# First layer's output projection: heads scaled on ScalarE, the gate applied on VectorE in one instruction

## The chip, the cores and the metric

The kernel runs on one core of one Trainium2 chip. The metric is the device time of one execution in microseconds (us); the median of a few executions stands for a kernel. One execution was also recorded by the profiler, and all rows below come from that one.

The engines are named as the profile names them: PE is TensorE's matmul, ACT is ScalarE, DVE is VectorE, POOL is GpSimd, SP is SyncE. ACTq is a DMA issued from ACT's queue.

## The reference, cut to what matters

A two-layer streaming encoder on 1152 tokens (1024 of a prompt, 128 of running streams), model width 1024. The first layer mixes tokens with an mLSTM of 8 heads of 128 values, the second with attention; each is followed by a SwiGLU. The change is in the end of the first mixer: each head of `h` is normalised by its own root mean square, weighed with a gain and a gate, and projected.

```python
h = h.transpose(1, 0, 3, 2, 4).reshape(bsz, t, A_HEADS, A_DV)
h = h * lax.rsqrt(jnp.mean(h * h, axis=-1, keepdims=True) + EPS)
h = h.reshape(bsz, t, A_V_WIDTH) * g_head.astype(f32)
h = (h * jax.nn.sigmoid(o.astype(f32))).astype(xn.dtype)
return h @ w_out, c, n, m
```

## The kernel before, in words

The program is a row of stages. The stage of the change is the tag `A3`: the first layer's output projection (`w_out`, a `Linear`), then the SwiGLU and two more projections of the same chain. A later stage, tag `B2`, does the same for the second layer's output projection with the other kind of tile, `gated`, where a tile is multiplied by its gate and nothing else.

`Linear` makes the product of 1152 tokens by 1024 columns in two blocks of 512 columns, and each block in nine tiles of 128 tokens. All matmuls are fp32 in three passes: input and weights are each split into a rounded high part and a low remainder (L676 to L678). The weights' split is POOL's work, in quarters of a block: L63 makes the high part, L641 the low part. PE waits for a quarter only when it comes to it.

The input tiles are made by `Activations`, kind `mlstm`, while the first block of columns runs. For each tile t of 128 tokens by 1024:

- ACT loads two rows of data from its own DMA queue, the head values into `tok` (L255; the profile names the memory `A_raw_b`) and the gate into `b_in` (L256; `A_wide`). There are two slots for each. The loads of tile t+2 stand in `high(t)`, behind tile t's two evictions.
- ACT squares the tile into a scratch tile (L277), DVE sums the squares by head (L326) and turns the sums into means (L327, 128x8), ACT takes the root (L279), DVE the reciprocal (L335). The scratch tile is one for all tiles, so squares and sums of successive tiles alternate.
- The gate is multiplied by the gain: for tiles 0 and 1 by DVE (L324), for the others by POOL (L246, `scale_gates`). In POOL's order tile 2's gate stands between the third and the fourth quarter of the first block's weights, those of tiles 3 to 8 behind the fourth quarter and ahead of the second block's weights.
- `weigh`: DVE runs over the 8 heads, one `scalar_tensor_tensor` of 128x128 for each, tile times reciprocal (one number for each token and head) times gate, in place (L340).
- PE transposes the tile by eight 128x128 matmuls (L381) into two PSUM banks; ACT evicts them as the high part (L287), DVE makes the low part (L350).

DVE adds PE's result to the residual stream (L769) and comes back to the next tile. On each engine the order is that of the code, so a waiting instruction holds all that stands behind it on its engine.

PE's order is: transposes of tiles 0 and 1, matmuls of tile 0, transposes of tile 2, matmuls of tile 1, and so on. ACT's order is: loads of tiles 0 and 1; squares and root of tile 0, of tile 1; then for each t evictions of tile t, loads of tile t+2, squares and root of tile t+2.

Of the kernel before, what the change touches and what calls it, by code (L numbers as in the profile page):

```python
# [7 lines left out]
ACT = mybir.ActivationFunctionType  # L8
ALU = mybir.AluOpType
# [9 lines left out]
NT = T_ALL // P  # L19
# [4 lines left out]
A_H, A_QK, A_V = 8, 64, 128  # L24
# [41 lines left out]
class Chain:  # L66
# [3 lines left out]
    def __init__(self, engine, sem):  # L70
        self.engine, self.sem, self.n, self.base = engine, sem, 0, 0
# [91 lines left out]
def f32(ap):  # L163

    return ap.bitcast(fp32)
# [41 lines left out]
class Activations:  # L207
# [3 lines left out]
    def __init__(self, nc, g, s, xth, xtl, kind, tok, psum, a=None, b=None, gain_row=None, x_arrives=False,  # L211
                 gain=None, b_in=None, junk=None):
        self.x_arrives = x_arrives
        self.g, self.xth, self.xtl, self.kind, self.a, self.b, self.gain_row = g, xth, xtl, kind, a, b, gain_row
        self.tok, self.psum = tok, psum
        self.gain_loaded, self.tile_made = s.sem("x_gain_loaded"), s.sem("tile_made")
        self.transposed, self.high_done, self.low_done = s.sem("transposed"), s.sem("high_done"), s.sem("low_done")
        self.square_done, self.mean_done, self.root_done, self.chain_sem = (s.sem(n) for n in ("x_square", "x_mean", "x_root", "x_chain"))
        if kind != "gated":
            self.gain = s.sb("x_gain", [P, D]) if gain is None else gain  # L220
        if kind == "norm":
            self.ss, self.rms = s.sb("x_ss", [P, NT]), s.sb("x_rms", [P, NT])
        else:
            self.b_in = s.sb("b_in", [P, self.SLOTS, D]) if b_in is None else b_in
            self.a_loaded = [s.sem(f"a_loaded{i}") for i in range(self.SLOTS)]
            self.b_loaded = [s.sem(f"b_loaded{i}") for i in range(self.SLOTS)]
            self.b_scaled = s.sem("b_scaled")
        if kind == "mlstm":
            self.junk = s.sb("junk", [P, D]) if junk is None else junk
            self.ss, self.rms = s.sb("h_ss", [P, self.SLOTS, A_H]), s.sb("h_rms", [P, self.SLOTS, A_H])  # L230

# [26 lines left out]
    def root(self, act, t):  # L258

        if self.kind == "gated" or t >= NT:  # L260
            return
        k = t % self.SLOTS
        if self.kind == "norm":
            if self.x_arrives:
                if t + X_AHEAD < NT:
                    act.dma_start(self.g.x[:, t + X_AHEAD, :], self.g.x_tile(t + X_AHEAD)).then_inc(self.g.x_loaded[t + X_AHEAD], 16)
                act.wait_ge(self.g.x_loaded[t], 16)
            if t >= self.SLOTS:
                act.wait_ge(self.transposed, 2 * (t - self.SLOTS) + 2)
            act.activation(self.tok[:, k, :], self.g.x[:, t, :], ACT.Square, accum_out=self.ss[:, t:t + 1]).then_inc(self.square_done, 1)  # L270
            act.wait_ge(self.mean_done, t + 1)
            act.activation(self.rms[:, t:t + 1], self.ss[:, t:t + 1], ACT.Sqrt).then_inc(self.root_done, 1)
            return
        act.wait_ge(self.a_loaded[k], t // self.SLOTS * 16 + 16)
        if t:
            act.wait_ge(self.mean_done, t)
        act.activation(self.junk[:, :], self.tok[:, k, :], ACT.Square).then_inc(self.square_done, 1)  # L277
        act.wait_ge(self.mean_done, t + 1)
        act.activation(self.rms[:, k], self.ss[:, k], ACT.Sqrt).then_inc(self.root_done, 1)  # L279

    def high(self, act, t):

        if t >= NT:
            return
        for q in range(2):
            act.wait_ge(self.transposed, 2 * t + q + 1)
            act.activation(self.xth[:, 4 * q:4 * q + 4, t * P:(t + 1) * P],  # L287
                           self.psum[q][:, :].rearrange("p (c n) -> p c n", n=P), ACT.Copy).then_inc(self.high_done, 1)
        self.load(act, t + self.SLOTS)
        self.root(act, t + self.SLOTS)  # L290

    def make(self, dve, c, t):

        if t >= NT:
            return
        k = t % self.SLOTS
        tile = self.tok[:, k, :]
        if self.kind == "norm":
            dve.wait_ge(self.square_done, t + 1)
            dve.tensor_scalar(self.ss[:, t:t + 1], self.ss[:, t:t + 1], 1.0 / D, EPS, ALU.mult, ALU.add).then_inc(self.mean_done, 1)  # L300
            dve.wait_ge(self.root_done, t + 1)
            c.link(dve.reciprocal(self.rms[:, t:t + 1], self.rms[:, t:t + 1]))
            if t == 0:
                dve.wait_ge(self.gain_loaded, 16)
            dve.scalar_tensor_tensor(tile, self.g.x[:, t, :], self.rms[:, t:t + 1], self.gain[:, :],
                                     ALU.mult, ALU.mult).then_inc(self.tile_made, 1)
            return
        if self.kind == "gated":
            dve.wait_ge(self.a_loaded[k], t // self.SLOTS * 16 + 16)
            dve.wait_ge(self.b_loaded[k], t // self.SLOTS * 16 + 16)  # L310
            dve.tensor_tensor(tile, tile, self.b_in[:, k, :], ALU.mult).then_inc(self.tile_made, 1)
            return
        self.mean(dve, c, t)
        self.weigh(dve, c, t)

    def mean(self, dve, c, t):

# [8 lines left out]
        c.link(dve.tensor_reduce(self.ss[:, k], self.junk[:, :].rearrange(self.HV, v=A_V), axis=AX.X, op=ALU.add))  # L326
        dve.tensor_scalar(self.ss[:, k], self.ss[:, k], 1.0 / A_V, EPS, ALU.mult, ALU.add).then_inc(self.mean_done, 1)  # L327

    def weigh(self, dve, c, t):

        if t >= NT:
            return
        k = t % self.SLOTS
        dve.wait_ge(self.root_done, t + 1)
        c.link(dve.reciprocal(self.rms[:, k], self.rms[:, k]))  # L335
        if t >= self.SLOTS:
            dve.wait_ge(self.b_scaled, t - self.SLOTS + 1)
        for h in range(A_H):
            cols = slice(h * A_V, (h + 1) * A_V)
            ins = dve.scalar_tensor_tensor(self.tok[:, k, cols], self.tok[:, k, cols], self.rms[:, k, h:h + 1], self.b_in[:, k, cols], ALU.mult, ALU.mult)  # L340
        ins.then_inc(self.tile_made, 1)

    def low(self, dve, c, t):

        if t >= NT:
            return
        for q in range(2):
            dve.wait_ge(self.high_done, 2 * t + q + 1)
            cs, ts = slice(4 * q, 4 * q + 4), slice(t * P, (t + 1) * P)
            dve.tensor_tensor(self.xtl[:, cs, ts], self.psum[q][:, :].rearrange("p (c n) -> p c n", n=P),  # L350
                              f32(self.xth[:, cs, ts]), ALU.subtract).then_inc(self.low_done, 1)
        if self.kind == "mlstm" and t == 0:
            self.weigh(dve, c, 1)
        self.make(dve, c, t + self.SLOTS)

    def start_act(self, act):
# [5 lines left out]
    def start_dve(self, dve, c):  # L362
        if self.kind == "mlstm":
            self.mean(dve, c, 0)
            self.weigh(dve, c, 0)
            self.mean(dve, c, 1)
            return
        for t in range(self.SLOTS):
            self.make(dve, c, t)
# [1974 lines left out]
def fox_prompt(nc, g, q_d, k_prompt, v_prompt, ncp_d, o_d, cache_k):  # L2344
# [57 lines left out]
    with Scope(nc, "fprompt") as s:  # L2402
# [33 lines left out]
        with nc.Block() as block:  # L2436
# [95 lines left out]
            def _(pe):  # L2532
# [112 lines left out]
                for j in range(B_PAIRS):  # L2645
                    for bt in range(BATCHES):
                        for half in range(2):
                            ahead(j, 4 * bt + 4 + 2 * half)
                            ahead(j, 4 * bt + 5 + 2 * half)
                            if half == 0:  # L2650
                                if bt == 0 and j:
                                    turn_out(j - 1, 1)
                                if bt in SUMS_BATCH:
                                    turn_out(j, SUMS_BATCH[bt])
                            fill(fillers(j, 2 * bt + half))
                        weigh(j, bt)
# [146 lines left out]
def fox_running(nc, g, q_d, cache_k, cache_v, k_sample, v_sample, half_d, o_d):  # L2803
# [8 lines left out]
    with Scope(nc, "frun") as s:  # L2812
# [27 lines left out]
        with nc.Block() as block:  # L2840
# [45 lines left out]
            def _(pe):  # L2886
# [70 lines left out]
                def stream(i, slot):  # L2957

                    more = exists(i + 1)
                    scores(i, slot, 0)  # L2960
                    if more:
                        turn_k(i + 1, 1 - slot, 0)
                    scores(i, slot, 1)
                    if more:
                        turn_k(i + 1, 1 - slot, JH)
                    turn(i, 0)
                    turn(i, 1)
                    weigh(i, slot, 0)
                    weigh(i, slot, 1)
# [251 lines left out]
```

## Time and profile before

| | us |
|---|---|
| median of 3 runs | 3272.67 |
| lowest and highest of them | 3268.12, 3275.17 |
| the profiled execution, time | 3275.03 |
| the profiled execution, span of its trace | 3273.4 |
| PE busy | 3048.2 (93%) |
| DVE busy | 1403.6 (43%) |
| ACT busy | 816.8 (25%) |
| POOL busy | 1497.3 (46%) |

PE is busy 93% of the span, so the time is PE's work and what PE waits for. The stage of the change lies between about 496 and 660 us of the span. Times in the rows are us from the span's start.

### The profile page before, as it was taken

The page shows a single profiled execution, that of the slowest core. Times are in us where ns is not written, and L with a number is a line of the kernel's source. Part 1 is how long each engine was busy: PE and PEld are TensorE (multiplying, and loading weights), DVE is VectorE, ACT ScalarE, POOL GpSimd, SP SyncE. Part 2 cuts the span into 40 slices and gives each one's busy share as a digit, 9 for nine tenths or more (in the row PEclk, how much of TensorE's full clock was granted, in tenths as well). Part 3 has the DMA queues.
Part 4 walks back from the last instruction along what each step waited for, and adds up shares of the span by engine and source line. Part 5 has one row for each costly group of instructions (what it writes and reads, how often), then busy time and mean ns, then how long its engine had stood idle before and what let it go on. Part 6 is the DMA issues. An engine that isn't in the chain of part 4 may idle for free. (4 is left out here: it accounts for less than half of the span.)

```text
span 3273.4 us, 41209 instructions
## 1 busy us (share of the span) xinstructions
PE 3048.2 (93%) x16234; PEld 2497.3 (76%) x16234; DVE 1403.6 (43%) x2175; ACT 816.8 (25%) x1542; POOL 1497.3 (46%) x1019
## 2 busy tenths in 40 slices
PE   7999975899999999999999789997699999999999
PEld 6787854698888888888788566665478888888887
DVE  3013537563333356664152165532347333324564
ACT  3113322232333310031111134443214223331100
POOL 4322323447777643433233046660152767765332
PEclk9999987899999999999999879998899999999999
DMA  4325445222222252222222143317542122124321
GB/s 139 102 72 152 133 137 163 96 67 94 68 70 78 72 207 82 80 61 93 83 74 84 51 111 92 88 34 274 188 169 85 61 94 81 62 76 174 116 82 58
DMA packets 223735, 335.60 MB, mean 103 GB/s; under 512 B 37509, under 2 KB 143337, under 8 KB 223545
## 3 DMA queue, kind: packets, MB, share of 16 engines
q1 hardware_dynamic: 188936, 266.11, 25.5%
q10 hardware_dynamic: 32688, 61.62, 5.2%
q0 software_dynamic: 1920, 5.24, 0.4%
q8 instruction: 131, 2.15, 0.3%
q14 instruction: 60, 0.48, 0.1%
HBM read 239.06 MB, written 85.87 MB: 99 GB/s over the span
## 5 line engine op out<-in xcount | busy, mean ns | idle before, releaser
L2498 POOL TENSOR_TENSOR fprompt_acc<-fprompt_acc,fprompt_prob 128x512 f32<-128x512 f32 (+3 forms) x160 | 152.4, 952 | 60.7 <-ACT fprompt_prob L2684 44.8
L1464 DVE TENSOR_TENSOR g_x<-B_bank,g_x 128x512 f32<-128x512 f32 x180 | 123.3, 690 | 115.0 <-PE B_bank L1257 114.9
L63 POOL TENSOR_TENSOR A_w1h<-A_raw_a,g_one 128x1024 fp32r<-128x1024 f32 (+1 forms) x33 | 74.2, 2250 | 200.8 <-PE A_bank L678 110.4
L1464 DVE TENSOR_TENSOR g_x<-A_bank,g_x 128x512 f32<-128x512 f32 x180 | 123.0, 689 | 85.4 <-PE A_bank L1257 85.4
L676 PE MATMUL A_bank<-A_w,A_xth 128*128 128x512 f32 x360 | 143.5, 399 | 1.3 <-DVE A_wide L783 1.3
L678 PE MATMUL A_bank<-A_w,A_xtl 128*128 128x512 f32 x360 | 141.9, 394 | 0.0
L677 PE MATMUL A_bank<-A_w,A_xth 128*128 128x512 f32 x360 | 141.7, 394 | 0.0
L676 PE MATMUL A_bank<-A_w1h,A_xth 128*128 128x512 f32 x360 | 141.2, 392 | 0.0
L678 PE MATMUL A_bank<-A_w1h,A_xtl 128*128 128x512 f32 x360 | 140.2, 389 | 0.0
L677 PE MATMUL A_bank<-A_w1l,A_xth 128*128 128x512 f32 x360 | 140.1, 389 | 0.0
L2684 ACT ACTIVATE fprompt_prob<-fprompt_scores 128x512 f32<-128x512 f32 (+1 forms) x192 | 88.6, 490 | 150.2 <-PE fprompt_scores L2591 79.3
L63 POOL TENSOR_TENSOR A_w<-A_raw_a,g_one 128x1024 fp32r<-128x1024 f32 (+2 forms) x25 | 49.3, 1972 | 154.5 <-DMA A_raw_a<-in_w_qg_b_dram 48.7
L2740 DVE TENSOR_REDUCE fprompt_mx<-fprompt_turn 128x1 f32<-128x512 f32 (+1 forms) x192 | 97.3, 552 | 48.6 <-PE fprompt_turn L2570 40.6
L858 PE MATMUL mprompt_gate<-g_og_w,AX_xth 128*128 128x256 f32 x288 | 89.7, 312 | 5.9 <-PEq L124 4.1
L1176 PE MATMUL B_bank<-B_xth,B_w 128*128 128x512 f32 x240 | 94.5, 394 | 0.0
L1176 PE MATMUL A_bank<-A_xth,A_w 128*128 128x512 f32 x240 | 94.5, 394 | 0.0
L1178 PE MATMUL B_bank<-B_xtl,B_w 128*128 128x512 f32 x240 | 93.5, 390 | 0.0
L1178 PE MATMUL A_bank<-A_xtl,A_w 128*128 128x512 f32 x240 | 93.5, 390 | 0.0
L1177 PE MATMUL A_bank<-A_xth,A_w 128*128 128x512 f32 x240 | 93.4, 389 | 0.0
L1177 PE MATMUL B_bank<-B_xth,B_w 128*128 128x512 f32 x240 | 93.4, 389 | 0.0
L2568 PE MATMUL fprompt_turn<-fprompt_kx,fprompt_qx 128*128 128x512 f32 (+1 forms) x192 | 71.3, 434 | 20.1 <-DVE fprompt_qy L2732 6.9
L859 PE MATMUL mprompt_gate<-g_og_w,AX_xth 128*128 128x256 f32 x288 | 82.6, 287 | 0.0
(678 smaller groups left out, 9257.9 us busy)
## 6 DMA issues: line engine op xcount, KB each, us to landing
frun_v<-in_cache_v_dram SPq DMA_DIRECT2D x8, 2048.0 KB, 8.9
A_hidden_in<-hidden SPq DMA_DIRECT2D x10, 1152.0 KB, 5.3
B_hidden_in<-hidden SPq DMA_DIRECT2D x10, 1152.0 KB, 5.4
A_raw_b<-in_w_gu_dram SPq DMA_DIRECT2D x11, 1024.0 KB, 5.1
B_raw_b<-in_w_gu_dram SPq DMA_DIRECT2D x11, 1024.0 KB, 5.1
A_raw_a<-in_w_gu_dram SPq DMA_DIRECT2D x10, 1024.0 KB, 5.1
hidden<-A_wide SPq DMA_DIRECT2D x40, 256.0 KB, 2.1
B_raw_a<-in_w_gu_dram SPq DMA_DIRECT2D x10, 1024.0 KB, 5.2
```

The costliest lines, as they stand in the source:

```text
L63: return pool.tensor_tensor(out, in_, ones, ALU.mult)
L676: pe.matmul(bank[:, :], self.mem.xth[:, k, xs], self.wh[par][:, k], start=(k == 0), stop=False)
L677: pe.matmul(bank[:, :], self.mem.xth[:, k, xs], self.wl[par][:, k], start=False, stop=False)
L678: ins = pe.matmul(bank[:, :], self.mem.xtl[:, k, xs], self.wh[par][:, k], start=False, stop=(k == KC - 1))
L858: pe.matmul(self.to(u), self.xth[:, k, xs], self.wh[b % 2][:, k], start=(k == 0), stop=False)
L1176: pe.matmul(bank[:, :], h, self.xh[a][:, k], start=(k == 0), stop=False)
L1177: pe.matmul(bank[:, :], l, self.xh[a][:, k], start=False, stop=False)
L1178: ins = pe.matmul(bank[:, :], h, self.xl[a][:, k], start=False, stop=(k == self.HALF - 1))
L1464: dve.tensor_tensor(xs, self.mem.bank[self.Y_BANKS[u % len(self.Y_BANKS)]][:, :], xs, ALU.add).then_inc(self.added, 1)
L2498: pool.tensor_tensor(to, to, new, ALU.add).then_inc(summed, 1)
L2684: act.activation(prob[:, count % PROBS, at:CB], ps[e][:, at:CB], ACT.Exp).then_inc(exp_done, 1)
L2740: dve.tensor_reduce(mx[:, e, a // CB, qt:qt + 1], bank(j, ("max", e, n))[:, 0:b - a], axis=AX.X, op=ALU.max).then_inc(max_done, 1)
```

## The change

For each tile, ACT now multiplies the 8 heads of 128x128 by their reciprocal, in place (`ACT.Copy` with a scale of one number for each token), behind the root. It waits for the reciprocal with a new semaphore (`inverse_done`) and tells DVE with another (`scaled`). DVE then multiplies the tile of 128x1024 by the gate in one `tensor_tensor`. The old `weigh` is cut into `invert` (the reciprocal) and `weigh` (the product). For tile 1 the reciprocal is moved ahead of the low parts of tile 0; its product stays behind them. DMAs, PE and POOL have the instructions that they had.

```diff
@@ root(act, t) @@
         act.wait_ge(self.mean_done, t + 1)
         act.activation(self.rms[:, k], self.ss[:, k], ACT.Sqrt).then_inc(self.root_done, 1)
+        act.wait_ge(self.inverse_done, t + 1)
+        for h in range(A_H):
+            cols = slice(h * A_V, (h + 1) * A_V)
+            ins = act.activation(self.tok[:, k, cols], self.tok[:, k, cols], ACT.Copy, scale=self.rms[:, k, h:h + 1])
+        ins.then_inc(self.scaled, 1)
@@ make(dve, c, t) @@
         self.mean(dve, c, t)
-        self.weigh(dve, c, t)
+        self.invert(dve, t)
+        self.weigh(dve, t)
...
-    def weigh(self, dve, c, t):
+    def invert(self, dve, t):
...
         dve.wait_ge(self.root_done, t + 1)
-        c.link(dve.reciprocal(self.rms[:, k], self.rms[:, k]))
+        dve.reciprocal(self.rms[:, k], self.rms[:, k]).then_inc(self.inverse_done, 1)
+
+    def weigh(self, dve, t):
...
         if t >= self.SLOTS:
             dve.wait_ge(self.b_scaled, t - self.SLOTS + 1)
-        for h in range(A_H):
-            cols = slice(h * A_V, (h + 1) * A_V)
-            ins = dve.scalar_tensor_tensor(self.tok[:, k, cols], self.tok[:, k, cols], self.rms[:, k, h:h + 1], self.b_in[:, k, cols], ALU.mult, ALU.mult)
-        ins.then_inc(self.tile_made, 1)
+        dve.wait_ge(self.scaled, t + 1)
+        dve.tensor_tensor(self.tok[:, k, :], self.tok[:, k, :], self.b_in[:, k, :], ALU.mult).then_inc(self.tile_made, 1)
@@ start_dve(dve, c) @@
         if self.kind == "mlstm":
             self.mean(dve, c, 0)
-            self.weigh(dve, c, 0)
+            self.invert(dve, 0)
+            self.weigh(dve, 0)
             self.mean(dve, c, 1)
+            self.invert(dve, 1)
             return
```

ACT's queue in the middle of the first block, before: the root of a tile, the two evictions of the tile made before it, the two loads of the next tile, its squares, its root. The tile is `A3_raw_b`, the reciprocals are `A3_h_rms`.

```order
L279 ACTIVATE A3_h_rms<-A3_h_ss 128x8
L287 ACTIVATE A3_xth<-A3_bank6 128x4x128
L287 ACTIVATE A3_xth<-A3_bank7 128x4x128
L255 DMA A3_raw_b<-mlstm_h 128x1024
L256 DMA A3_wide<-qkvo 128x1024
L277 ACTIVATE A3_tok<-A3_raw_b 128x1024
```

The same place of the changed kernel:

```order
L280 ACTIVATE A3_h_rms<-A3_h_ss 128x8
L284 ACTIVATE A3_raw_b<-A3_raw_b,A3_h_rms 128x128 x8
L293 ACTIVATE A3_xth<-A3_bank6 128x4x128
L293 ACTIVATE A3_xth<-A3_bank7 128x4x128
L256 DMA A3_raw_b<-mlstm_h 128x1024
L257 DMA A3_wide<-qkvo 128x1024
L278 ACTIVATE A3_tok<-A3_raw_b 128x1024
```

The eight scales stand ahead of the two evictions and of the next tile's loads.

DVE at the start of the first block, before: mean, reciprocal and heads of tile 0, then the gain and the mean of tile 1, the low parts of tile 0, then the reciprocal and the heads of tile 1.

```order
L327 TENSOR_SCALAR A3_h_ss<-A3_h_ss 128x8
L335 RECIPROCAL A3_h_rms<-A3_h_rms 128x8
L340 SCALAR_TENSOR_TENSOR A3_raw_b<-A3_raw_b,A3_h_rms,A3_wide 128x128 x8
L324 TENSOR_TENSOR A3_wide<-A3_wide,A3_gain 128x1024
L326 TENSOR_REDUCE A3_h_ss<-A3_tok 128x8
L327 TENSOR_SCALAR A3_h_ss<-A3_h_ss 128x8
L350 TENSOR_TENSOR A3_xtl<-A3_bank6,A3_xth 128x4x128
L350 TENSOR_TENSOR A3_xtl<-A3_bank7,A3_xth 128x4x128
L335 RECIPROCAL A3_h_rms<-A3_h_rms 128x8
L340 SCALAR_TENSOR_TENSOR A3_raw_b<-A3_raw_b,A3_h_rms,A3_wide 128x128 x8
```

The same place of the changed kernel:

```order
L334 TENSOR_SCALAR A3_h_ss<-A3_h_ss 128x8
L342 RECIPROCAL A3_h_rms<-A3_h_rms 128x8
L352 TENSOR_TENSOR A3_raw_b<-A3_raw_b,A3_wide 128x1024
L331 TENSOR_TENSOR A3_wide<-A3_wide,A3_gain 128x1024
L333 TENSOR_REDUCE A3_h_ss<-A3_tok 128x8
L334 TENSOR_SCALAR A3_h_ss<-A3_h_ss 128x8
L342 RECIPROCAL A3_h_rms<-A3_h_rms 128x8
L361 TENSOR_TENSOR A3_xtl<-A3_bank6,A3_xth 128x4x128
L361 TENSOR_TENSOR A3_xtl<-A3_bank7,A3_xth 128x4x128
L352 TENSOR_TENSOR A3_raw_b<-A3_raw_b,A3_wide 128x1024
```

Eight instructions have become one in both places, and tile 1's reciprocal stands ahead of tile 0's low parts.

## Rows read from the trace of the kernel before

**Rows 1.** Busy time of the engines in two stretches (columns in the first row).

```profile
core 0: us, PE busy (x) PEld busy (x) DVE busy (x) ACT busy (x) POOL busy (x), PEclk, DMA share, GB/s
580.00:590.00 10.00, 0.46 (x3) 0.03 (x1) 10.00 (x5) 0.00 (x0) 9.84 (x5) 0.67 0.33 105
620.00:640.00 20.00, 20.00 (x102) 16.85 (x101) 10.28 (x17) 6.02 (x13) 11.48 (x9) 1.00 0.20 79
```

**Rows 2.** PE's timeline (start, us, line, xcount, idle before and releaser), some transposes.

```profile
526.47 1.97 PE L381 MATMUL A_bank<-g_ident,A_raw_b 128*128 128x128 f32 x8 [5.01 <-DVE A_raw_b L340]
...
538.38 1.50 PE L381 MATMUL A_bank<-g_ident,A_raw_b 128*128 128x128 f32 x8 [2.64 <-DVE A_xtl L350]
...
596.03 1.94 PE L381 MATMUL A_bank<-g_ident,A_raw_b 128*128 128x128 f32 x8 [15.57 <-DVE A_xtl L350]
```

**Rows 3.** DVE's timeline, the heads of tiles 0, 2 and 8 and what follows.

```profile
507.99 11.44 DVE L340 SCALAR_TENSOR_TENSOR A_raw_b<-A_raw_b,A_h_rms,A_wide 128x128 f32<-128x128 f32 x8
...
529.96 7.67 DVE L340 SCALAR_TENSOR_TENSOR A_raw_b<-A_raw_b,A_h_rms,A_wide 128x128 f32<-128x128 f32 x8
...
577.85 16.83 DVE L340 SCALAR_TENSOR_TENSOR A_raw_b<-A_raw_b,A_h_rms,A_wide 128x128 f32<-128x128 f32 x8
594.61 0.68 DVE L769 TENSOR_TENSOR g_x<-A_bank,g_x 128x512 f32<-128x512 f32 x1
595.21 1.27 DVE L350 TENSOR_TENSOR A_xtl<-A_bank,A_xth 128x512 fp32r<-128x512 f32 x2
```

**Rows 4.** Timeline of one tile's loop in mid-block, from load to load, on ACT.

```profile
547.70 0.33 ACTq L255 DMA_DIRECT2D A_raw_b<-mlstm_h  x1
...
551.29 1.06 ACT L277 ACTIVATE A_tok<-A_raw_b 128x1024 f32<-128x1024 f32 x1 [2.41 <-DMA A_raw_b<-mlstm_h]
...
555.05 0.33 ACTq L255 DMA_DIRECT2D A_raw_b<-mlstm_h  x1
```

**Rows 5.** The same loop on DVE, and POOL's work in it.

```profile
552.38 1.22 DVE L326 TENSOR_REDUCE A_h_ss<-A_tok 128x8 f32<-128x1024 f32 x1 [0.22 <-ACT A_tok L277]
553.64 1.37 DVE L327 TENSOR_SCALAR A_h_ss<-A_h_ss 128x8 f32<-128x8 f32 x1
555.28 0.20 DVE L335 RECIPROCAL A_h_rms<-A_h_rms 128x8 f32<-128x8 f32 x1 [0.28 <-ACT A_h_rms L279]
555.52 2.19 DVE L340 SCALAR_TENSOR_TENSOR A_raw_b<-A_raw_b,A_h_rms,A_wide 128x128 f32<-128x128 f32 x8
...
552.60 2.38 POOL L246 TENSOR_TENSOR A_wide<-A_wide,A_gain 128x1024 f32<-128x1024 f32 x1 [4.97 <-DMA A_wide<-qkvo]
```

**Rows 6.** The second layer's single gate product: min/median/max in ns; POOL meanwhile.

```profile
L311 DVE TENSOR_TENSOR B_raw_b<-B_raw_b,B_wide x9: 1225/1585/3105, 2371.6 to 2425.9; 128x1024 f32<-128x1024 f32 x9
...
2373.44 2.87 POOL L63 TENSOR_TENSOR B_w<-B_raw_a,g_one 128x1024 fp32r<-128x1024 f32 x1
```

**Rows 7.** ACT's groups by shape: xcount, busy us, mean ns, idle before.

```profile
L872 ACT ACTIVATE mprompt_og_stage<-mprompt_og_stage,mprompt_og_half 128x256 f32<-128x256 f32 x36 | 18.4, 510 | 1.2
...
L2684 ACT ACTIVATE fprompt_prob<-fprompt_scores 128x256 f32<-128x256 f32 x32 | 11.2, 382 | 27.8 <-PE fprompt_scores L2593 27.6
...
L2684 ACT ACTIVATE fprompt_prob<-fprompt_scores 128x128 f32<-128x128 f32 x32 | 8.9, 277 | 7.3 <-PE fprompt_scores L2593 5.2
```

**Rows 8.** ACT's timeline where a load stands behind six evictions (attention stage).

```profile
1914.91 1.20 ACT L2668 ACTIVATE fprompt_kx<-fprompt_turn 64x512 fp32r<-64x512 f32 x2 [0.25 <-PE fprompt_turn L2553]
1915.79 0.38 ACTq L2710 DMA_DIRECT2D B_run_k<-in_cache_k_dram  x1
1916.13 1.19 ACT L2668 ACTIVATE fprompt_qx<-fprompt_turn 64x512 fp32r<-64x512 f32 x2
1917.35 1.19 ACT L2668 ACTIVATE fprompt_kx<-fprompt_turn 64x512 fp32r<-64x512 f32 x2
```

**Rows 9.** Timelines of ACT (tile 2's load) and POOL (a weight's low part).

```profile
522.08 0.33 ACTq L255 DMA_DIRECT2D A_raw_b<-mlstm_h  x1
...
516.16 2.34 POOL L641 TENSOR_TENSOR A_w<-A_raw_a,A_w 128x1024 fp32r<-128x1024 f32 x1
```

More of the change, by code:

```diff
@@ L228, in __init__ @@
         if kind == "mlstm":
+            self.inverse_done, self.scaled = s.sem("x_inverse"), s.sem("x_scaled")
             self.junk = s.sb("junk", [P, D]) if junk is None else junk
@@ L334, in weigh @@
         dve.wait_ge(self.root_done, t + 1)
-        c.link(dve.reciprocal(self.rms[:, k], self.rms[:, k]))
+        dve.reciprocal(self.rms[:, k], self.rms[:, k]).then_inc(self.inverse_done, 1)
+    def weigh(self, dve, t):
+        if t >= NT:
+            return
+        k = t % self.SLOTS
         if t >= self.SLOTS:
             dve.wait_ge(self.b_scaled, t - self.SLOTS + 1)
-        for h in range(A_H):
-            cols = slice(h * A_V, (h + 1) * A_V)
-            ins = dve.scalar_tensor_tensor(self.tok[:, k, cols], self.tok[:, k, cols], self.rms[:, k, h:h + 1], self.b_in[:, k, cols], ALU.mult, ALU.mult)
-        ins.then_inc(self.tile_made, 1)
+        dve.wait_ge(self.scaled, t + 1)
+        dve.tensor_tensor(self.tok[:, k, :], self.tok[:, k, :], self.b_in[:, k, :], ALU.mult).then_inc(self.tile_made, 1)
     def low(self, dve, c, t):
@@ L352, in low @@
         if self.kind == "mlstm" and t == 0:
-            self.weigh(dve, c, 1)
+            self.weigh(dve, 1)
         self.make(dve, c, t + self.SLOTS)
```

## The prediction

> **What bounds the kernel now.** I read the engines' shares first. PE is busy for 93% of the span, so a change off PE counts only where PE stands still. In the SwiGLU behind the changed stage PE is busy for all of 20.00 us [rows 1]; a delay or a gain at the projection's end is not absorbed there and moves the end of the program. So I looked for PE's pauses in the projection, in PE's timeline [rows 2], and asked of each what ended it. The largest is 15.57 us ahead of the transposes of tile 8, ended by DVE's low part; then 5.01 us ahead of tile 1's, ended by DVE's heads, and 2.64 us ahead of tile 2's.
>
> DVE's timeline tells why [rows 3]. The 8 heads of a tile take 2.19 us in mid-block [rows 5], but 11.44 us for tile 0, 7.67 us for tile 2 and 16.83 us for tile 8. In the stretch from 580 to 590 us DVE and POOL are busy 10.00 and 9.84 us of 10 while PE has 0.46 [rows 1]: POOL splits weights there, in instructions of about 2.3 us [rows 9]. 16.83 us for 8 heads is 2.1 us a head, one of POOL's instructions for each. So a DVE instruction with two inputs in SBUF gets its turn when POOL ends one, and heads of 128 columns pay this turn eight times in a tile. The low part behind them (595.21) is late for that reason alone, and PE with it.
>
> In mid-block there is a second limit, a loop on ACT [rows 4, 5]. From a tile's load to the squares it takes 3.59 us (547.70 to 551.29), to the sums 1.09 us (552.38), to the end of the means 2.63 us (555.01; L327 sits out POOL's gate of 552.60 to 554.98), and 0.04 us later the root has started and the next load goes out: 7.35 us a tile. The heads are not in this loop; DVE does them while the load is under way.
>
> **What the change does, part by part.**
>
> *The heads on DVE.* Nine times 8 instructions become nine times one of 128x1024. The nearest row is the second layer's projection, where this very product stands: 1.23 us alone, 3.10 us at worst beside POOL's weights, and POOL's L63 beside it took 2.87 us [rows 6], so the product waits for at most one of POOL's instructions and POOL then for it. I take 2.4 us where POOL is busy (bounds 1.23 and 3.10), 1.23 us where it is not.
>
> *The heads on ACT.* No row shows a 128x128 copy in SBUF with a scale read from memory. From below: 0.28 us, the 128x128 exponential. From above: L872 has such an operand and 256 columns at 0.51 us, less the 0.105 us between the two sizes of L2684 (0.382 and 0.277), so 0.405 us [rows 7]. Run one behind the other, 8 take 2.2 to 3.2 us; I take 2.6 us, pitch 0.30. This stands in front of the product, on the tile's own path.
>
> The Trainium skill speaks against such a move: "ScalarE: Activation LUTs", Rules for kernel authors, wants multiplications on VectorE. For the instruction alone the trace agrees, 2.19 us on DVE against my 2.6; by that rule alone the last tile's path would grow by 2.6 + 1.23 - 2.19 = 1.6 us and the kernel be slower by as much (the third rival). What the rule leaves out is the turn beside POOL, 16.83 - 2.19 = 14.6 us at tile 8.
>
> *The new wait.* Behind the root ACT now waits for the reciprocal. Queued behind that wait are the scales, the two evictions of the tile before and the next tile's two loads. The loads are what matters: they start the loop. The reciprocal starts 0.23 us after the load's present time (555.05 to 555.28), and the scales can start where the heads start now, 0.24 us later. So the loop grows by 0.47 us plus d, the time for which the load is still held once the scales may start: 7.82 + d.
>
> How long is d? The load must pass 8 scales and 2 evictions. Today it goes out with two evictions still ahead of it. In the attention stage a load went out at 1915.79, while the second eviction of six ran and four more had yet to start [rows 8]. So ACT's queue lets a load out at least four instructions early; then the load goes at the sixth of the ten, five pitches of 0.30 to 0.40, d = 1.5 to 2.0. The lower bound is 0. I take 0.6, nearer to the row of today than to the bound, since nothing in rows 8 shows that four is the limit.
>
> The Trainium skill gives ScalarE's queue a depth of 8 ("Advanced Engine Details and Errata", Engine Queue Depths); by it, as an estimate, the load would go at the second scale, d = 0.3, and the sum below would be 2 us better. No run here shows that depth.
>
> *The start.* Scales of tile 0 from 507.99 to 510.6, its product ends at about 513.0 instead of 519.43. The way from there to tile 2's load took 2.65 us (519.43 to 522.08 [rows 3, 9]); now DVE's gain product and means of tile 1 fall among POOL's last instructions, which end at 518.50 [rows 9]. Bounds for the root are 514.5 (nothing waits) and 520 (everything does, and POOL is delayed by the products); I take 518.3. Scales of tile 1 then start at 518.8, the load of tile 2 goes at 518.8 + d. From a load to the heads of its tile it took 7.88 us (522.08 to 529.96), so tile 2's scales start at 526.7 + d. Most of the 6.4 us gained at tile 0 is thus lost: ACT must scale tile 1 before it evicts tile 0, and POOL's turns now fall on tile 1.
>
> *Mid-block.* Tiles 3 to 8 follow at 7.82 + d each: tile 8's scales start at 526.7 + d + 6 x (7.82 + d) = 573.6 + 7d. With d = 0.6 that is 577.8, what it was before (577.85): what the start and tile 2 gain, the longer loop eats. POOL's gates and the second block's weights hang on the same loads and keep their place. PE works behind the tiles; its results are wanted by DVE's residual sum two tiles later, so it doesn't reach back into the loop.
>
> *The end.* Tile 8: scales 2.6 us, product 2.4 us among POOL's weights, DVE free at 577.8 + 5.0 = 582.8 instead of 594.61. In general it is 573.6 + 7d + 5.0 - 594.61 = 7d - 16.0 us. Residual sum, low part, transposes and PE's last two tiles follow as now. **The sum is -11.8 us.** POOL's weights are delayed by the one product; PE comes to the second block two tiles later, which covers that.
>
> That the reciprocal of tile 1 moved ahead costs nothing: DVE waited for tile 0's eviction there.
>
> **Rivals.**
>
> *The queue is short (d from 1.4 to 2.3).* If ACT's queue holds no more than rows 8 show, d is 1.5 to 2.0, tile 8's scales start at 584 to 588, and the change is worth -5.5 to -2.0 us: 3267 to 3271. For it: the row shows four, not more. Against: the load in that row went out during an eviction, not with the start of one, so something else may have held it.
>
> *ACT becomes the bound, and it is slower than before.* If the load goes out only when all scales and both evictions have started, d is 8 x 0.30 + 0.5 = 2.9, and 3.7 with a pitch of 0.40. Then 7d - 16.0 is +4.3 to +9.9 us: 3277 to 3283. It decides from d = 2.3 on. For it: the evictions stand behind the scales in ACT's order, and the load behind the evictions. Against: rows 4 and 8 both show a load ahead of evictions that had not started.
>
> *The turn is lost all the same.* If the one product at tile 8 waited for the whole row of POOL's weights, it would end as the heads do, and only the longer path is left, 2.6 + 1.23 - 2.19 = 1.6 us: 3274. Against: the longest product in rows 6 is 3.10 us, beside POOL's weights.
>
> **How the numbers follow.** The profiled execution took 3275.03 us (span 3273.4), the median is 3272.67, 2.4 us less; the sum is a difference within the span and I take it from the median: 3272.67 - 11.8 = 3261. Chances: the forecast with d up to 1.3: 0.70. The short queue: 0.17. ACT as the bound: 0.08, of which 0.06 is slower by over 0.2%. The lost turn: 0.05. A difference of 0.2% (6.5 us) is about what a measurement of this kernel can tell from no change. Faster by more needs d below 1.36: 0.72 with a part of the neighbouring case. Within: 0.22. Slower: 0.06. The range: d = 0 gives -16.0, scales and product of tile 8 at their lower bounds (2.2 and 1.23 us) another -1.6, so 3255; at the other end d = 2.0 gives -2.0, 3270.5. I give 3255 to 3270.
>
> **What would show each step.** In the changed kernel: at tile 8 one product of 1.2 to 3.1 us and PE's pause ahead of the last transposes down from 15.57 to some 3 us; 8 scales of 0.3 to 0.4 us each; from load to load 8.1 to 8.8 us in mid-block, with the load 0.3 to 1 us behind the first scale; the first transposes of tile 1 at about 524.5 instead of 526.47; and 12 us less at the end of the first block, kept to the end of the program. The forecast is wrong if the load goes out only behind the last scale, if the product waits for more than one of POOL's instructions, or if a scale takes over 0.5 us.

## The result and the profile after

The changed kernel takes 3256.7 us (median of 6 executions) against 3272.85 us (median of 6) before. The ratio is 0.9943, 95% interval 0.9932 to 0.9955; it leaves out one disturbed execution of 7600.58 us that the median still counts, and puts the kernel at 3254.2 us, 18.6 us faster (14.7 to 22.3). Forecast were 11.8 us and a range from 3255 up: the direction and the cause came true, the size was too small, and the low end of the range lies 0.8 us above what the ratio gives.

The profiled execution has a span of 3254.1 us. PE's timeline, same columns as in [rows 2], shows the transposes of tiles 1, 2, 3, 7 and 8:

```profile
524.68 1.97 PE L394 MATMUL A_bank<-g_ident,A_raw_b 128*128 128x128 f32 x8 [8.99 <-DVE A_raw_b L352]
...
533.43 1.04 PE L394 MATMUL A_bank<-g_ident,A_raw_b 128*128 128x128 f32 x8
...
540.80 1.16 PE L394 MATMUL A_bank<-g_ident,A_raw_b 128*128 128x128 f32 x8 [0.85 <-DVE A_xtl L361]
...
572.01 1.16 PE L394 MATMUL A_bank<-g_ident,A_raw_b 128*128 128x128 f32 x8 [1.17 <-DVE A_xtl L361]
...
581.26 1.94 PE L394 MATMUL A_bank<-g_ident,A_raw_b 128*128 128x128 f32 x8 [2.63 <-DVE A_xtl L361]
```

The pause of 15.57 us ahead of tile 8 is down to 2.63 us, and that of 2.64 us ahead of tile 2 is gone. The one ahead of tile 1 grew from 5.01 to 8.99 us, although its transposes start 1.79 us earlier: tile 0's start 5.77 us earlier (519.49 to 513.72), and most of that is lost on tile 1, as forecast. Ahead of each of tiles 3 to 7 PE now pauses 0.85 to 1.24 us, where it paused before only ahead of tiles 6 and 7 (0.92 and 0.58): the loop on ACT is longer now. Tile 8's transposes start 14.77 us earlier (596.03 to 581.26).

DVE's timeline shows the products of tiles 0, 2 and 8 where the heads of [rows 3] stood, and what follows tile 8; the last row is the residual sum of tile 8, where the first block ends:

```profile
511.32 2.34 DVE L352 TENSOR_TENSOR A_raw_b<-A_raw_b,A_wide 128x1024 f32<-128x1024 f32 x1 [2.51 <-ACT A_raw_b L284]
...
529.94 2.32 DVE L352 TENSOR_TENSOR A_raw_b<-A_raw_b,A_wide 128x1024 f32<-128x1024 f32 x1 [2.59 <-ACT A_raw_b L284]
...
577.61 2.31 DVE L352 TENSOR_TENSOR A_raw_b<-A_raw_b,A_wide 128x1024 f32<-128x1024 f32 x1 [2.59 <-ACT A_raw_b L284]
579.84 0.68 DVE L782 TENSOR_TENSOR g_x<-A_bank,g_x 128x512 f32<-128x512 f32 x1
580.44 1.27 DVE L361 TENSOR_TENSOR A_xtl<-A_bank,A_xth 128x512 fp32r<-128x512 f32 x2
...
594.71 0.69 DVE L782 TENSOR_TENSOR g_x<-A_bank,g_x 128x512 f32<-128x512 f32 x1 [4.75 <-PE A_bank L691]
```

11.44, 7.67 and 16.83 us have become 2.34, 2.32 and 2.31. POOL's timeline beside the last of them:

```profile
574.47 1.90 POOL L63 TENSOR_TENSOR A_w1h<-A_raw_a,g_one 128x1024 fp32r<-128x1024 f32 x1
576.44 2.40 POOL L654 TENSOR_TENSOR A_w1l<-A_raw_a,A_w1h 128x1024 fp32r<-128x1024 f32 x1
578.80 2.87 POOL L63 TENSOR_TENSOR A_w1h<-A_raw_a,g_one 128x1024 fp32r<-128x1024 f32 x1
```

The product was ready at 577.61, in the midst of POOL's L654. It ended at 579.92, 1.08 us after POOL's instruction (578.84), and POOL's next took 2.87 us instead of 1.90: one turn, paid once by each.

ACT's timeline in mid-block, as in [rows 4]:

```profile
543.35 0.40 ACT L284 ACTIVATE A_raw_b<-A_raw_b,A_h_rms 128x128 f32<-128x128 f32 x1 [0.27 <-DVE A_h_rms L342]
543.39 0.33 ACTq L256 DMA_DIRECT2D A_raw_b<-mlstm_h  x1
543.66 0.39 ACT L284 ACTIVATE A_raw_b<-A_raw_b,A_h_rms 128x128 f32<-128x128 f32 x1
...
543.96 1.85 ACT L284 ACTIVATE A_raw_b<-A_raw_b,A_h_rms 128x128 f32<-128x128 f32 x6
545.71 1.06 ACT L293 ACTIVATE A_xth<-A_bank 128x512 fp32r<-128x512 f32 x2
...
551.25 0.33 ACTq L256 DMA_DIRECT2D A_raw_b<-mlstm_h  x1
```

The load goes out at 543.39, 0.04 us behind the start of the first scale, with seven scales and two evictions still ahead of it. That is d: 0.04 us where I had put 0.6. From load to load it is 7.86 us, against 7.35 in [rows 4]. A scale takes 0.40 us at a pitch of 0.31 (0.30 was estimated).

To compare executions I cut each span in three, for this kernel and for all the experiments: from the first load of the changed stage to the residual sum of tile 8 (the end of the first block), from there to the last store of the second layer's gate (DMA L732, `fox_out_gate`), and from there to the first load of the second layer's output projection (the attention).

| kernel | first block | to the end of the chain | attention | median, us |
|---|---|---|---|---|
| before | 113.6 | 1246.6 | 507.2 | 3272.85 |
| changed | 97.6 | 1246.6 | 503.4 | 3256.7 |
| changed, again (e1) | 96.5 | 1246.6 | 500.7 | 3254.03 |
| eight products (e2) | 117.5 | 1246.5 | 500.9 | 3277.27 |
| weights wait (e3) | 96.4 | 1246.9 | 500.7 | 3249.26 |
| loads first (e4) | 97.4 | 1246.5 | 502.6 | 3258.48 |
| load late (e5) | 116.6 | 1246.6 | 504.4 | 3276.33 |
| two passes (e6) | 96.7 | 1246.5 | 507.5 | 3251.46 |
| two passes, weights wait (e7) | 91.7 | 1246.9 | 504.7 | 3251.34 |
| changed, weights wait (e8) | 95.3 | 1246.8 | 500.5 | 3250.94 |

The first three columns are of one profiled execution each. The first block is 16.0 us shorter; what is gained there is neither lost nor added to in the 1246.6 us behind it. The attention, where nothing was changed, takes 500.5 to 507.5 us, with no order by kernel. The difference lies in PE's own busy time there: 412.3 and 413.3 us in the two long ones (before and e6), 406.3 and 405.6 in two short ones (e1 and e8); why is not shown. That scatter hides differences of some 5 us in a time of the whole, so verdicts on small differences below are read from the first block.

### The profile page after: what moved, and what is told of

The parts are those of the page before. It is cut to its first block and busy times, and to the rows that moved or that the text cites. A ratio compares the mean times of both kernels' runs of the same rounds, so it can differ in the third digit from the quotient of the medians.

```text
span 3254.1 us, 41218 instructions
## 1 busy us (share of the span) xinstructions
PE 3042.7 (94%) x16234; PEld 2494.4 (77%) x16234; DVE 1368.9 (42%) x2112; ACT 839.3 (26%) x1614; POOL 1502.6 (46%) x1019
## 5 line engine op out<-in xcount | busy, mean ns | idle before, releaser
L63 POOL TENSOR_TENSOR A_w1h<-A_raw_a,g_one 128x1024 fp32r<-128x1024 f32 (+1 forms) x33 | 75.4, 2286 | 201.0 <-PE A_bank L691 110.5
L1477 DVE TENSOR_TENSOR g_x<-A_bank,g_x 128x512 f32<-128x512 f32 x180 | 123.0, 689 | 85.4 <-PE A_bank L1270 85.3
L63 POOL TENSOR_TENSOR A_w<-A_raw_a,g_one 128x1024 fp32r<-128x1024 f32 (+2 forms) x25 | 50.4, 2017 | 142.8 <-DMA A_raw_a<-in_w_qg_b_dram 48.5
```

The source lines that it names most:

```text
L63: return pool.tensor_tensor(out, in_, ones, ALU.mult)
L1477: dve.tensor_tensor(xs, self.mem.bank[self.Y_BANKS[u % len(self.Y_BANKS)]][:, :], xs, ALU.add).then_inc(self.added, 1)
```

## The experiments

**e1, the changed kernel once more.** No edit. Is the rest of the span's 19.3 us, beyond the 16.0 of the first block, the change's?

> The changed kernel as it is, once more, against the kernel before. Theory (the load goes out 0.04 us behind the first scale, so the last tile is ready 14.8 us earlier): the first block of columns ends some 15.4 us earlier in the trace, and every run of it repeats that. The further 4 us of the span that the first comparison showed lie in the attention stages, 1880 to 2350 us, and are scatter: in this profile the attention takes another time. Median 3254 to 3259 us. Rival (the further 4 us belong to the change): the attention stages are again 4 us shorter than in the kernel before, median 3252 to 3255.

Measured: 3254.03 us, ratio 0.995 (0.9936 to 0.9964), so 16.4 us (11.8 to 20.9); first block 96.5 us, attention 500.7. By itself that does not decide: the attention is again shorter than before's 507.2, as the rival has it, and the median lies just where the two forecasts overlap. What decides is the table. The attention differs by 2.7 us between two executions of one kernel; e2 below has 500.9 us with a first block slower than before, and e6 has 507.5 with a fast one. So a short attention does not come with the change, and the change is worth the 16 to 17 us of the first block.

**e2, the gate head by head.** ScalarE scales as in the changed kernel; only the number of VectorE's instructions goes back to eight.

```diff
-        dve.tensor_tensor(self.tok[:, k, :], self.tok[:, k, :], self.b_in[:, k, :], ALU.mult).then_inc(self.tile_made, 1)
+        for h in range(A_H):
+            cols = slice(h * A_V, (h + 1) * A_V)
+            ins = dve.tensor_tensor(self.tok[:, k, cols], self.tok[:, k, cols], self.b_in[:, k, cols], ALU.mult)
+        ins.then_inc(self.tile_made, 1)
```

> ScalarE scales as in the changed kernel, but VectorE multiplies by the gate head by head, eight products of 128x128 for each tile. Theory (each VectorE instruction with two SBUF inputs waits for the end of one of GpSimd's instructions): the eight products of tile 8 take 14 to 17 us beside GpSimd's weights, those of tile 0 some 9 to 11 us, TensorE's pause ahead of the last transposes is about 14 us again, and the kernel is at 3271 to 3276 us, no better than before. Rival (the change helps because it takes instructions and time from VectorE): the eight products cost only the fixed part of seven more instructions, 1 us a tile, and the kernel is at 3256 to 3260 us.

Measured: 3277.27 us, ratio 1.0019 (1.0007 to 1.003), 6.2 us slower than before; first block 117.5 us. DVE's timeline, tile 0, a tile of mid-block, and tile 8:

```profile
509.61 8.81 DVE L354 TENSOR_TENSOR A_raw_b<-A_raw_b,A_wide 128x128 f32<-128x128 f32 x8 [2.51 <-ACT A_raw_b L284]
...
545.79 1.71 DVE L354 TENSOR_TENSOR A_raw_b<-A_raw_b,A_wide 128x128 f32<-128x128 f32 x8 [2.59 <-ACT A_raw_b L284]
...
585.35 12.15 DVE L354 TENSOR_TENSOR A_raw_b<-A_raw_b,A_wide 128x128 f32<-128x128 f32 x8 [2.59 <-ACT A_raw_b L284]
```

The same eight products take 1.71 us alone and 12.15 us beside POOL's weights. It ends at 597.50, just behind the end of an instruction of POOL's at 597.36 (`595.42 1.94 POOL L63`): the six of POOL's instructions that ended in between were paid one by one. It is less than the 14 to 17 us expected because two of the eight products got in without a wait, 0.28 us each; the other six took 1.4 to 2.4 us. PE's pause ahead of the last transposes is 11.70 us, where some 14 were expected, and the time is 1 us above the 3271 to 3276 forecast. With the turns back, the whole gain is gone and the longer path and loop remain. So ScalarE's help alone is a loss here; the gain is the one instruction in place of eight.

**e3, no change at all but POOL's weights later.** The kernel before, with one wait more in `Linear.pool`:

```diff
+            if b == 1 and self.own and self.own.kind == "mlstm":
+                pool.wait_ge(self.own.tile_made, NT)
             for h in range(self.QUARTERS):
```

> The kernel before with one wait more: GpSimd begins the weights of the second block only when VectorE has weighed tile 8; VectorE runs its eight heads as before, ScalarE scales nothing. Theory (the turn beside GpSimd is the cost): the heads of tile 8 take 2.2 us instead of 16.83, the last transposes start at about 581.5 instead of 596.03, GpSimd ends its weights at about 597.5, soon enough for the second block, and the kernel is at 3257 to 3260 us without any of the change. Tiles 0 and 2 keep their 11 and 8 us. Rival (what the change gains comes from the work that ScalarE took over): the kernel stays at 3270 to 3275 us.

Measured: 3249.26 us, ratio 0.9939 (0.9923 to 0.9955); first block 96.4 us, with ScalarE untouched. DVE's and POOL's timelines (heads of tiles 0, 2 and 8; then POOL's first weight of the second block):

```profile
506.14 11.45 DVE L340 SCALAR_TENSOR_TENSOR A_raw_b<-A_raw_b,A_h_rms,A_wide 128x128 f32<-128x128 f32 x8
...
528.04 7.62 DVE L340 SCALAR_TENSOR_TENSOR A_raw_b<-A_raw_b,A_h_rms,A_wide 128x128 f32<-128x128 f32 x8
...
575.35 2.19 DVE L340 SCALAR_TENSOR_TENSOR A_raw_b<-A_raw_b,A_h_rms,A_wide 128x128 f32<-128x128 f32 x8
...
577.62 1.89 POOL L63 TENSOR_TENSOR A_w1h<-A_raw_a,g_one 128x1024 fp32r<-128x1024 f32 x1 [2.81 <-DVE A_raw_b L340]
```

The heads of tile 8 take 2.19 us when POOL is still; tiles 0 and 2, where POOL works on, keep their 11.45 and 7.62. The time is 8 us below the 3257 to 3260 expected. In the first block, 17.2 us shorter where 14.5 were reckoned, PE's last two tiles also ran faster (from the last transposes to the residual sum of tile 8, 12.1 us against 14.1 before); the rest is of the size of the attention's scatter and is not traced to a cause. All of the change's gain is to be had without it, by a wait that keeps two engines apart for 2 us.

**e4, loads and evictions ahead of the scales.** In the changed kernel's `high`, the scales of tile t+1 move behind the loads of tile t+2 (cut here: they leave `root` for a function `scale` of their own, and `root` keeps those of tile 0):

```diff
...
         self.load(act, t + self.SLOTS)
+        self.scale(act, t + 1)
         self.root(act, t + self.SLOTS)
```

> The changed kernel with ScalarE's order turned: behind the root of a tile come the evictions of the tile before and the next tile's loads, and then the wait for the reciprocal and the scales. Theory (the loop from load to load is what the new wait made longer, 7.85 us against 7.35): the loop falls back to 7.35 to 7.45 us, the scales of a tile come 0.6 us later behind the evictions, and the last transposes start 2 to 3 us earlier than in the changed kernel; 3251 to 3255 us. Rival (mid-block is set by TensorE or by GpSimd's gates): the loop stays at 7.8 us or more and the time is that of the changed kernel or 1 us more.

Measured: 3258.48 us, ratio 0.9964 (0.9952 to 0.9976), above the 3251 to 3255 expected; first block 97.4 us. The theory fell: the load does go out at once, but the loop is 8.0 us. Counted from the stage's first load, the last transposes start 85.3 us on, against 84.2 and 84.4 in the changed kernel. ACT's and DVE's timelines of one round:

```profile
548.53 0.33 ACTq L256 DMA_DIRECT2D A_raw_b<-mlstm_h  x1
548.64 0.58 ACT L301 ACTIVATE A_xth<-A_bank 128x512 fp32r<-128x512 f32 x1
...
549.59 2.44 ACT L292 ACTIVATE A_raw_b<-A_raw_b,A_h_rms 128x128 f32<-128x128 f32 x8
552.25 1.06 ACT L278 ACTIVATE A_tok<-A_raw_b 128x1024 f32<-128x1024 f32 x1 [0.22 <-DMA A_raw_b<-mlstm_h]
556.53 0.21 ACT L280 ACTIVATE A_h_rms<-A_h_ss 128x8 f32<-128x8 f32 x1 [3.21 <-DVE A_h_ss L343]
556.54 0.33 ACTq L256 DMA_DIRECT2D A_raw_b<-mlstm_h  x1
...
552.14 1.23 DVE L361 TENSOR_TENSOR A_raw_b<-A_raw_b,A_wide 128x1024 f32<-128x1024 f32 x1 [3.17 <-ACT A_raw_b L292]
553.28 0.68 DVE L791 TENSOR_TENSOR g_x<-A_bank,g_x 128x512 f32<-128x512 f32 x1
553.88 1.28 DVE L370 TENSOR_TENSOR A_xtl<-A_bank,A_xth 128x512 fp32r<-128x512 f32 x2
555.08 1.21 DVE L342 TENSOR_REDUCE A_h_ss<-A_tok 128x8 f32<-128x1024 f32 x1
```

Squares (552.25) wait 0.22 us for the load, and DVE's sums (555.08) start right behind its low part, without idle time. The round runs through the work itself: evictions and scales (548.64 to 552.0), product, residual sum, low part and sums on DVE (552.14 to 556.3), the root, evictions again. The load was the limit of mid-block by a little only; a second loop of 8.0 us stands behind it. The rival named PE or POOL for that and is wrong too: it is ACT and DVE taking turns, tied by the scales.

**e5, the load held until the scales are done.** The opposite edit in `load`:

```diff
             act.wait_ge(self.transposed, 2 * (t - self.SLOTS) + 2)
+            if self.kind == "mlstm":
+                act.wait_ge(self.scaled, t)
```

> The changed kernel, but the next tile's two loads also wait until ScalarE has scaled the tile (d of the prediction from 0.04 to about 2.5 us). Theory (the end of the first block moves by 7d): from load to load 10.2 to 10.4 us instead of 7.85, the last transposes start 16 to 18 us later than in the changed kernel, at 597 to 599 us of the span, and the kernel is at 3269 to 3274 us, the whole gain gone. Rival (mid-block has slack, the loads are early enough either way): the loop stays under 8.5 us and the kernel within 4 us of the changed one.

Measured: 3276.33 us, ratio 1.0014 (1.0004 to 1.0024), 4.6 us slower than before and 2 us above the 3269 to 3274 expected; first block 116.6 us. ACT's timeline:

```profile
548.80 2.45 ACT L286 ACTIVATE A_raw_b<-A_raw_b,A_h_rms 128x128 f32<-128x128 f32 x8 [0.27 <-DVE A_h_rms L344]
...
551.34 0.33 ACTq L258 DMA_DIRECT2D A_raw_b<-mlstm_h  x1
...
559.09 2.45 ACT L286 ACTIVATE A_raw_b<-A_raw_b,A_h_rms 128x128 f32<-128x128 f32 x8 [0.27 <-DVE A_h_rms L344]
...
561.63 0.33 ACTq L258 DMA_DIRECT2D A_raw_b<-mlstm_h  x1
```

d is 2.54 us (548.80 to 551.34), the loop 10.29 us, and the first block is 19.0 us longer than in the changed kernel; 7 x (2.54 - 0.04) = 17.5 was the term for it. Counted from the stage's first load, the last transposes start 17.8 us later (101.9 against 84.2); the other 1.2 us are PE's last two tiles (596.33 to 611.01 us, against 581.26 to 594.71). So seven times d is right as a rule, and the rival in which the change ends slower than before is what happens when the queue does not run ahead. That ACT let the load pass nine waiting instructions is what the change lives by.

**e6, two products on VectorE.** The kernel before, ScalarE untouched, `weigh` in two passes:

```diff
-        for h in range(A_H):
-            cols = slice(h * A_V, (h + 1) * A_V)
-            ins = dve.scalar_tensor_tensor(self.tok[:, k, cols], self.tok[:, k, cols], self.rms[:, k, h:h + 1], self.b_in[:, k, cols], ALU.mult, ALU.mult)
-        ins.then_inc(self.tile_made, 1)
+        heads = self.tok[:, k, :].rearrange(self.HV, v=A_V)
+        c.link(dve.tensor_tensor(heads, heads, spread(self.rms[:, k], A_V), ALU.mult))
+        dve.tensor_tensor(self.tok[:, k, :], self.tok[:, k, :], self.b_in[:, k, :], ALU.mult).then_inc(self.tile_made, 1)
```

> The kernel before, ScalarE untouched; VectorE weighs a tile in two products of 128x1024 (heads times the reciprocal spread over the head's columns, then times the gate) instead of eight of 128x128. Theory (what counts is how many turns beside GpSimd a tile pays: 8 before, 1 in the changed kernel, 2 here): 2.4 us a tile in mid-block, 4 to 5 us at tile 8 instead of 16.83, the loop on ScalarE stays at 7.35 us, the last transposes start at 575 to 579 us, and the kernel is at 3247 to 3253 us, a little better than the changed one. Rival (ScalarE's help is needed): 3258 us or more.

Measured: 3251.46 us, ratio 0.9938 (0.9923 to 0.9953); first block 96.7 us, against 97.6 and 96.5 of the changed kernel. DVE's timeline, a tile of mid-block and tile 8, and POOL's beside the latter:

```profile
549.36 1.22 DVE L339 TENSOR_TENSOR A_raw_b<-A_raw_b,A_h_rms 128x1024 f32<-128x1024 f32 x1
550.62 1.22 DVE L340 TENSOR_TENSOR A_raw_b<-A_raw_b,A_wide 128x1024 f32<-128x1024 f32 x1
...
571.41 2.39 DVE L339 TENSOR_TENSOR A_raw_b<-A_raw_b,A_h_rms 128x1024 f32<-128x1024 f32 x1
573.84 3.27 DVE L340 TENSOR_TENSOR A_raw_b<-A_raw_b,A_wide 128x1024 f32<-128x1024 f32 x1
...
572.80 3.22 POOL L640 TENSOR_TENSOR A_w1l<-A_raw_a,A_w1h 128x1024 fp32r<-128x1024 f32 x1
575.99 2.87 POOL L63 TENSOR_TENSOR A_w1h<-A_raw_a,g_one 128x1024 fp32r<-128x1024 f32 x1
```

Two turns cost 5.7 us (4 to 5 were expected) where one costs 2.3 and eight cost 16.8. The loop in mid-block stays at 7.2 to 7.4 us. Counted from the stage's first load, tile 8's first product starts 4.6 us earlier than the changed kernel's product (75.9 against 80.5), and the second turn takes 3.4 us of that again. PE's last two tiles then run at a granted clock of 0.59 (578.4 to 582.4), as in the changed kernel, and take 13.7 us. The time is that of the changed kernel. ScalarE's help is not needed.

**e7 and e8, the wait of e3 on top of e6 and of the changed kernel.**

> The two products of 128x1024 on VectorE, and GpSimd begins the weights of the second block only when VectorE has weighed tile 8. Theory: tile 8 takes 2.4 us instead of 4 to 5, the first block ends 2 us earlier than with the two products alone, the weights come just in time for the second block, 3244 to 3250 us. Rival (the second block now waits for its weights, which start later against a first block that ends earlier): TensorE pauses 1 to 4 us in the second block's first tile and the time is that of the two products alone or worse.

> The changed kernel, and GpSimd begins the weights of the second block only when VectorE has weighed tile 8. Theory (one product pays one turn, so little is left): the product of tile 8 takes 1.23 us instead of 2.31, the last transposes start 1 us earlier, 3252 to 3257 us, within scatter of the changed kernel. Rival (the wait gives its 20 us on top of the change): under 3245 us.

Measured: e7 3251.34 us, ratio 0.9936 (0.9919 to 0.9952), first block 91.7 us; e8 3250.94 us, ratio 0.9941 (0.9922 to 0.996), first block 95.3 us. Tile 8 takes 1.23 us for each product in both; e7's two, on DVE:

```profile
571.80 1.23 DVE L339 TENSOR_TENSOR A_raw_b<-A_raw_b,A_h_rms 128x1024 f32<-128x1024 f32 x1
573.06 1.23 DVE L340 TENSOR_TENSOR A_raw_b<-A_raw_b,A_wide 128x1024 f32<-128x1024 f32 x1
```

The wait gives 1.2 to 2.3 us on top of the change, not its 17, so both remove the same turns; e8's theory holds, with a time 1 us under its range. e7 has the shortest first block of all, 22 us under the kernel before and 5.0 under e6, where 2 were expected; 1.6 of these are PE's last two tiles (12.1 us against 13.7). The rival there, PE waiting for late weights, is small: the second block's first tile takes 5.74 us from one residual sum to the next (587.74 to 593.48), against 5.44 elsewhere. Its time is above the 3244 to 3250 expected, and in the time of the whole e7 can't be told from e6 or e8: the attention scatters (504.7 us in its profile, 500.5 in e8's).

## What was right in the prediction, and the step that failed

- **What bounds the stage: right.** PE waited for DVE's heads, and these for POOL. e2 brings the waits back with the new work in place, e3 removes them with the old work in place. The rule was put too narrowly as one for instructions with two inputs in SBUF: L327 has one input, and took 1.37 us beside POOL [rows 5] but 0.17 us where POOL stood still, in the kernel before:

```profile
539.99 0.17 DVE L327 TENSOR_SCALAR A_h_ss<-A_h_ss 128x8 f32<-128x8 f32 x1
```

- **The product at tile 8: right.** 2.31 us, 2.4 taken. The scales: 2.45 us, 2.6 taken. In mid-block a tile's own way is 1.6 us longer (3.78 us from the first scale to the end of the product, against 2.19 for the heads), as forecast, and that is more than paid.
- **The start: right.** Scales of tile 1 started at 519.25 (518.8 taken), and the stage itself started 0.6 us later in this execution.
- **d: the step that failed, a term that was mis-sized.** "I take 0.6" was a choice between 0 and 1.5; it is 0.04. Seven times the difference is 3.9 us, and with d = 0.04 the sum reads -15.7. Two of the prediction's own signs missed by it: the load 0.3 to 1 us behind the first scale, and 8.1 to 8.8 us from load to load. Measured at the same place, DVE's residual sum behind tile 8: 594.61 to 579.84, -14.8, or -15.4 with the stage's start taken out. The row that I bounded it with [rows 8] showed four instructions waiting ahead of a load, and I read that count as what the queue could do. The trace of before has another reading. The six evictions there wait in turn for three groups of PE's transposes, of which the last ends at 1915.75:

```profile
1913.93 1.82 PE L2553 MATMUL fprompt_turn<-g_ident,fprompt_kq 128*128 128x128 f32 x12
```

  The load went out at 1915.79, 0.04 us behind the end of the last wait ahead of it. In [rows 4] it is 0.04 us again (means to 555.01, load at 555.05). So in the rows of before, too, a load went out right behind the last wait ahead of it, whatever stood unstarted in between, and d = 0 was the end of the range that they spoke for.

- **The depth of the queue.** For ScalarE's queue the Trainium skill gives 8 ("Advanced Engine Details and Errata", Engine Queue Depths), from which I had estimated d = 0.3. This trace shows a load out with nine instructions not yet started and a tenth begun 0.04 us before, so a depth of 8, as I had counted it, did not hold it here. What that 8 counts no run shows; the estimate from it was nearer than my 0.6.
- **PE's clock: a smaller term, left out.** I had let PE's last two tiles follow "as now". The granted clock was 0.50 (the lower of its two levels, 1.2 GHz) from 596 to 600 us in the kernel before, after a pause of 15.57 us; in the changed kernel it was 0.59 from 581 to 585 after 2.63 us, so mostly the lower level; in e1 it was 1.00 (the upper level, 2.4 GHz) at the same place after 2.35 us. Rows of before, of after, of e1 and of e4 (stretch, length, busy us of PE, PEld, DVE, ACT, POOL; PEclk, DMA share, GB/s):

```profile
596.00:600.00 4.00, 3.97 (x14) 3.52 (x15) 2.46 (x4) 1.20 (x2) 0.00 (x0) 0.50 0.89 283
```

```profile
581.00:585.00 4.00, 3.73 (x15) 3.34 (x16) 2.70 (x5) 1.19 (x2) 3.92 (x3) 0.59 0.24 91
```

```profile
581.00:585.00 4.00, 4.00 (x22) 3.34 (x23) 2.33 (x4) 1.13 (x2) 3.92 (x3) 1.00 0.24 71
```

```profile
581.00:585.00 4.00, 4.00 (x22) 3.31 (x21) 2.03 (x4) 1.14 (x2) 3.92 (x3) 1.00 0.50 171
```

  From the last transposes to the residual sum of tile 8 it takes 14.1, 13.4 and 12.1 us in before, in the changed kernel and in e1 (596.03 to 610.15, 581.26 to 594.71, 580.99 to 593.12): 0.7 to 2.0 us more for the change. The length of the pause alone does not decide it: in e4 the clock stayed at 1.00 after 3.01 us. What does stays open. e4's transposes of tile 8:

```profile
580.69 1.16 PE L403 MATMUL A_bank<-g_ident,A_raw_b 128*128 128x128 f32 x8 [3.01 <-DVE A_xtl L370]
```

- **The range: too short at its low end.** It went down to 3255, with d = 0 and the lowest costs, and 3254.2 was measured. It had no room for PE's clock, nor for the scatter of the attention, 7 us in these profiles, which shifts the time of every kernel here.
- **The short queue and ACT as the bound: wrong for the change.** e5 makes the second one true by hand, 4.6 us slower than before (3.0 in the first block), where the rule 7d - 16.0 with d = 2.54 says +1.8. No run has a d between 0.04 and 2.54, so the short queue's 1.5 to 2.0 rests on the same rule.
- **The lost turn: wrong.** The product waited for one of POOL's instructions.

## What to carry to other kernels

Where VectorE and GpSimd both work from SBUF, as here, count VectorE's instructions that wait for GpSimd, not their columns: eight small ones paid the wait for GpSimd's current instruction up to eight times, one large one once. Before moving work to a third engine, look whether GpSimd's work can start 2 us later, or whether the small instructions can be merged where they are; here either gave the same gain without the third engine. When a wait is added ahead of a load on the same queue, the question is what the load is held by: look in the trace for the end of the last wait ahead of a load, not only for the instructions that it passes. One kernel with the load held back by hand shows what the delay is worth.

## What the runs showed of the hardware

- ACT's queue let a DMA out 0.04 us behind the start of an activation, while seven activations of the same kind and two more stood ahead of it in the program and had not started.
- POOL and DVE made way for each other by whole instructions: beside a 128x1024 product of DVE (1.23 us alone, 2.31 us here), POOL's next instruction took 2.87 us instead of 1.90.
- Not every DVE instruction waited for POOL: a 128x8 TENSOR_SCALAR with one input in SBUF did (1.37 us against 0.17); the residual sum at 579.84, with one input in PSUM, took its 0.68 us in the midst of POOL's instruction of 578.80 to 581.67.
- Ahead of tile 8's transposes, a pause of PE of 2.63 us was followed by a granted clock of 0.59 and one of 2.35 us by 1.00, in two executions of one kernel; in e4 one of 3.01 us was followed by 1.00.
